# A gated recurrence worked in two pairs of heads, with its gates in eight PSUM banks and the adaLN parts around it in single steps

## The chip, the cores and the metric

The kernel runs on one core of one Trainium2 chip. Its time is the device time of one execution in microseconds. The profile is of one more execution, taken by the hardware profiler. Engines: PE (TensorE, matmuls), PEld (its weight loads), DVE (VectorE), ACT (ScalarE), POOL (GpSimd), SP (SyncE, which here only issues DMAs).

## The reference

A two-layer decoder trunk over 256 tokens of width 1024, all in float32. Each layer has a token mixer and then a mixture of experts, each with a residual. Each sub-layer's input is modulated by adaLN: a vector `c` times a weight gives shift, scale and gate. Layer 0 mixes with a convolution module; layer 1 with the gated recurrence below, which the change is about. The experts are top-1 of 4 groups, top-2 of 8 experts in it, each with three 2 MB weights.

```python
def rglru_block(h, wy, by, wx, bx, cw, cb, wa, ba, wi, bi, lam, wo, bo):
    y = jax.nn.gelu(h @ wy + by)
    u = causal_depthwise_conv(h @ wx + bx, cw, cb)          # 4 taps
    uh = u.reshape(bsz, s, LRU_HEADS, LRU_HEAD_DIM)         # 4 heads of 256
    r = sigmoid(einsum("bshi,hij->bshj", uh, wa) + ba)
    ig = sigmoid(einsum("bshi,hij->bshj", uh, wi) + bi)
    log_a = -LRU_C * r * softplus(-lam)
    a = exp(log_a)
    b_term = sqrt(-expm1(2.0 * log_a)) * (ig * u)
    hs = scan over time: hs[t] = a[t] * hs[t-1] + b_term[t]
    return (hs * y) @ wo + bo

# reference(), layer i
    mod = c_act @ ada_w[i] + ada_b[i]
    sh1, sc1, g1, sh2, sc2, g2 = split(mod, 6)              # parts 6*i to 6*i+5
    x = x + g1 * mixer(modulate(rmsnorm(x), sh1, sc1))
    x = x + g2 * hier_moe(modulate(rmsnorm(x), sh2, sc2))
# after both layers: parts 12 and 13 from fin_ada_w modulate the last norm
```

## The kernel before, in words

Everything is laid out with channels on the partitions: eight chunks of 128 channels by 256 tokens. The program is five instruction streams written out by hand, one for each engine (`sync`, `gpsimd`, `scalar`, `vector`, `tensor`), tied together by semaphores. Each engine works strictly in the order of its stream; a wait holds up everything behind it on that engine. Nothing is planned by a compiler: the order of the work around the change is the order of these lines.

*The recurrent mixer.* PE projects `h` with `wy` and `wx` (`proj_all`: the first half of the contraction for all eight output chunks, then the second half, chunk by chunk, into PSUM banks 0 to 3). DVE does the four-tap convolution into `u` (tile `C`, lines 1359 to 1371). PE then makes the gate products (L1742 to L1752), head by head: r and i gates of head h go into banks 2*(h mod 2) and the next one, so heads 2 and 3 wait until ACT has read heads 0 and 1 out (`rg_ready`). ACT (L788 to L799) takes for each head a Sigmoid of the r gate (into `Dd`) and of the i gate (into `vflat`, a view of `V`), and after two heads their `decay`: Tanh and Exp, alternating, each Exp waiting for its Tanh. POOL (L559 to L562) multiplies the i gate by `u`. DVE (L1375 to L1393) makes the argument of the root for all four heads, ACT takes four roots (L800 to L802), and DVE then does for each head a multiply, two scans over time and the products with `y`, which signal `hs_ready`, one for each chunk. The output projection (L1757) starts at the first of these. Its second half signals the output chunks in pairs; `out_proj` on DVE (L909) adds each with its gate to `X`, ACT squares it, and PE sums the squares (`mean_square`, L1471) for the next norm.

*The adaLN parts.* A part is a 4 MB weight times `c`. For parts 9 to 12, DVE does it as eight multiply-add steps of 1024 columns (`ada_steps`, L848; `ada_rows` takes all eight at once, `take` a few). PE then sums over the partitions (`ada_cols`, L1453), and ACT copies the 8 columns back (`ada_back`, L596); each column sum waits for the copy of the one before. Parts 9 to 11 accumulate in a piece of `side` called `spare`, part 12 in `V`. Part 13 is summed by PE alone (`ada_sum`, L1435), ahead of the routing's logits (`route`, L1585). Before the change all eight steps of part 11 stand between the convolution and the roots on DVE, and those of part 12 between the last state and the output; the column sum of part 11 stands behind the gates on PE, that of part 12 behind the output projection.

*The loads.* SP issues all weight loads in one order, on one queue, each group behind a wait. Expert weights are streamed in six phases through three ring pieces of `wbuf` (32 KB a partition, 4 MB in all, each). `guess` loads experts 0 to 3 for a phase before the routing is known, `guess_aside` loads phases 3 and 4 of these into `side` and `adabuf`, lane by lane. In layer 1 the ring pieces first hold the recurrence's three weights, and ring 0 also adaLN part 11; `side` holds the gate weights, `spare` and `H`. So each of these loads waits for the last reader (L475 to L490). After the routing, SP reads the table and issues the routed loads turn by turn (L433).

## Time and profile before

| | us |
|---|---|
| three runs | 1305.06, 1305.42, 1310.38 |
| median | 1305.42 |
| the profiled execution | 1307.04 |
| its span | 1305.3 |
| PE busy | 997.9 (76%) |
| DVE busy | 613.1 (47%) |
| ACT busy | 363.7 (28%) |
| POOL busy | 59.4 (5%) |

The span runs from the first to the last instruction that the profiler saw; the rest of the execution's time lies around it. An engine's share is a mean over very different stages: two stretches of streaming experts (about 204 to 675 us and 850 to 1285 us), with the mixers before them. A float32 matmul shows as two records, so that eight matmuls count x16. In a timeline, neighbouring instructions of one kind are merged; the bracket at the end tells how long the engine was idle before and what released it.

### The profile page before, as it was taken

To read this page: it belongs to the slowest core of one execution; us is meant where nothing else is said; L and a number is where in the kernel's file an instruction comes from. 1 tells how busy PE (TensorE), PEld (TensorE's weight loads), DVE (VectorE), ACT (ScalarE), POOL (GpSimd) and SP (SyncE) were. 2 spreads that over 40 slices of the span, in tenths; PEclk is the share of its full clock that TensorE was granted. 3 is DMA by queue.
4 is the path that set the end of the run, shared out by engine and by line. 5 is a ranking of instruction groups with operands and counts; after the bars stand their busy time and mean duration, and the time that the engine had idled before them with its cause. 6 is when DMAs were issued, how large, how long until landed. Compare 5 with 4: busy or idle time off the path is not lost.

```text
span 1305.3 us, 17729 instructions
## 1 busy us (share of the span) xinstructions
PE 997.9 (76%) x6356; PEld 549.1 (42%) x6356; DVE 613.1 (47%) x1035; ACT 363.7 (28%) x405; POOL 59.4 (5%) x85
## 2 busy tenths in 40 slices
PE   6999899667767766786779978988575666757766
PEld 4786786523312221231237867844231212213324
DVE  2684767344434423444442697563243334244443
ACT  2203322313222212332223251323232222223232
POOL 0000200000000000000000650020000000000000
PEclk8899979978877877878989998898798878878989
DMA  9949966998997999989999987667989999999992
GB/s 349 304 171 379 363 258 243 422 417 337 422 422 306 396 422 420 396 331 404 422 417 398 409 323 300 258 271 325 423 327 420 422 403 422 422 422 422 422 422 87
DMA packets 88437, 473.12 MB, mean 362 GB/s; under 512 B 11560, under 2 KB 22344, under 8 KB 41544
## 3 DMA queue, kind: packets, MB, share of 16 engines
q1 hardware_dynamic: 87800, 472.29, 89.6%
q8 instruction: 28, 0.46, 0.1%
q10 hardware_dynamic: 592, 0.23, 0.1%
q14 instruction: 17, 0.14, 0.0%
HBM read 565.82 MB, written 1.05 MB: 434 GB/s over the span
## 4 chain that ended last, share of the span: by engine, by line
DMA 38%; PE 36%; DVE 14%; SPq 5%; issue 3%; ACT 2%; DVEq 1%; ACTq 0%
DMA wbuf<-in_moe_w_up 15%; DMA wbuf<-in_moe_w_down 15%; PE ps L1667 11%; PE ps L1707 7%; PE ps L1486 4%; DVE wbuf L1283 3%; DVE wbuf L1286 3%; DMA wbuf<-in_moe_w_gate 3%; SPq L433 3%; PE ps L1499 2%; DMA adabuf<-in_ada_w 2%; PE ps L1647 2%; SPq L471 2%; DMA wbuf<-in_ada_w 1%; DVE side L865 1%
## 5 line engine op out<-in xcount | busy, mean ns | idle before, releaser
L1667 PE MATMUL ps<-wbuf,rowsum 128*32 128x512 f32 x2368 | 350.1, 751 | 208.1 <-DVE wbuf L1286 192.0
L703 ACT ACTIVATE wbuf<-wbuf 128x2048 f32 x102 | 194.7, 1912 | 456.6 <-DMA wbuf<-in_moe_w_up 215.9
L1667 PEld LDWEIGHTS ps<-wbuf,rowsum 128*32 128x32 f32 x2368 | 95.0, 152 | 459.0 <-DVE wbuf L1286 224.7
L1283 DVE COPY wbuf<-wbuf 128x2048 f32 x102 | 125.1, 1226 | 342.6 <-DMA wbuf<-in_moe_w_up 182.3
L1707 PE MATMUL ps<-wbuf,V 128*32 128x512 f32 x1152 | 145.0, 652 | 44.2 <-DVE wbuf L1286 44.2
L1286 DVE COPY wbuf<-wbuf 128x2048 f32 x102 | 125.2, 1227 | 15.0 <-DVE wbuf L1283 9.8
L1707 PEld LDWEIGHTS ps<-wbuf,V 128*32 128x32 f32 x1152 | 37.1, 118 | 141.4 <-issue 85.4
L1647 PE MATMUL ps<-sg,V 128*128 128x256 f32 x304 | 73.4, 385 | 2.7 <-DVE V L1328 2.7
L1647 PEld LDWEIGHTS ps<-sg,V 128*128 128x128 f32 x304 | 55.2, 191 | 25.7 <-issue 15.0
L1486 PE MATMUL ps<-side,wbuf 128*128 128x256 f32 x256 | 57.4, 388 | 0.8 <-ACT side L621 0.8
L1486 PEld LDWEIGHTS ps<-side,wbuf 128*128 128x128 f32 x256 | 49.9, 195 | 8.1 <-issue 1.0
L954 DVE SCALAR_TENSOR_TENSOR trio<-V,par,trio 128x256 f32<-128x256 f32 x120 | 50.9, 483 | 1.0
L1306 DVE TENSOR_TENSOR V<-V,ps 128x512 f32<-128x512 f32 x19 | 13.1, 688 | 77.5 <-PE ps L1667 77.4
L1228 DVE SCALAR_TENSOR_TENSOR rowsum<-iota,valid,trio 128x256 f32<-128x256 f32 x76 | 31.8, 480 | 35.4 <-issue 35.4
L733 ACT ACTIVATE V<-ps 128x512 f32<-128x512 f32 x19 | 11.3, 597 | 114.7 <-PE ps L1707 114.7
L1499 PE MATMUL ps<-trio,wbuf 128*128 128x256 f32 x128 | 31.6, 412 | 11.6 <-DVE trio L1393 8.4
L1690 PE MATMUL ps<-ident,V 128*128 128x128 f32 x152 | 37.0, 387 | 2.6 <-DVE V L1306 2.6
L1690 PEld LDWEIGHTS ps<-ident,V 128*128 128x128 f32 x152 | 36.9, 326 | 3.7 <-DVE V L1306 3.2
L1499 PEld LDWEIGHTS ps<-trio,wbuf 128*128 128x128 f32 x128 | 26.6, 209 | 16.8 <-issue 12.5
L1641 PEld LDWEIGHTS ps<-trio 128*128 128x128 f32 x128 | 30.9, 336 | 3.3 <-issue 3.3
L1641 PE MATMUL ps<-trio 128*128 128x256 f32 x128 | 32.1, 409 | 0.0
L551 POOL TENSOR_TENSOR sg<-trio 128x512 f32<-128x512 f32 x4 | 5.0, 1254 | 575.7 <-ACT trio L761 575.5
(344 smaller groups left out, 1007.4 us busy)
## 6 DMA issues: line engine op xcount, KB each, us to landing
wbuf<-in_moe_w_gate SPq DMA_DIRECT2D x152, 1024.0 KB
wbuf<-in_moe_w_up SPq DMA_DIRECT2D x144, 1024.0 KB
wbuf<-in_moe_w_down SPq DMA_DIRECT2D x144, 1024.0 KB
adabuf<-in_ada_w SPq DMA_DIRECT2D x18, 2048.0 KB, 13.2
wbuf<-in_ada_w SPq DMA_DIRECT2D x3, 4096.0 KB, 19.0
wbuf<-in_cm_w SPq DMA_DIRECT2D x8, 1024.0 KB, 12.5
side<-in_moe_w_up SPq DMA_DIRECT2D x8, 1024.0 KB, 8.6
adabuf<-in_moe_w_down SPq DMA_DIRECT2D x8, 1024.0 KB, 9.5
```

The lines of the kernel that those rows point to most:

```text
L433: sp.dma_start(dst(j), experts_src(l)[ph // 2][bass.ds(ids[j] * P, P), (ph % 2) * PIECE:(ph % 2 + 1) * PIECE], cond=(flags[j] > 0)).then_i ...
L703: a.activation(piece(l, i, ph, PIECE), piece(l, i, ph, own), ACT.Copy).then_inc(m.lane1, 1)
L954: ins = v.scalar_tensor_tensor(out=acc, in0=vconf[:, ch, k:k + T], scalar=pcol(dw_col(k, ch)), in1=acc, op0=ALU.mult, op1=ALU.add)
L1283: v.tensor_copy(piece(l, i, ph, 2 * PIECE), piece(l, i, ph, own[0])).then_inc(m.lane23, 1)
L1286: v.tensor_copy(piece(l, i, ph, 3 * PIECE), piece(l, i, ph, own[1])).then_inc(m.lane23, 1)
L1486: last = mm(ps[:, bank, off:off + T], w[:, k, col:col + P], src[:, k, :], start=(k == 0), stop=(k == DC - 1), **kw)
L1499: mm(ps[:, n // 2, (n % 2) * T:(n % 2 + 1) * T], w[:, k, n * P:(n + 1) * P], src[:, k, :], start=(k == 0 and n % 2 == 0), stop=False, **kw)
L1641: last = mm(ps[:, b, (k % 2) * T:(k % 2 + 1) * T], htok[:, a, k:D:DC], pick[half][:, a, :], start=(a == 0 and k % 2 == 0), stop=(a == TT - ...
L1647: last = mm(ps[:, ch // 2, (ch % 2) * T:(ch % 2 + 1) * T], dn[:, ch * P:(ch + 1) * P], scat[:, :], start=(first and ch % 2 == 0), stop=Fal ...
L1667: last = mm(ps[SLOTS * j:SLOTS * (j + 1), bank, :], xg[:, SLOTS * j:SLOTS * (j + 1), 4 * h + k], piece(l, i, ph, j * PIECE)[:, k * F:(k + ...
L1690: last = mm(ps[:, 4, k * P:(k + 1) * P], hid[:, k:F:FC], ident[:], start=True, stop=True, **kw)
L1707: last = mm(ps[SLOTS * j:SLOTS * (j + 1), 6 + n, :], hidT[:, 2 * h + k, SLOTS * j:SLOTS * (j + 1)], piece(l, i, 4 + h, j * PIECE)[:, k * D ...
```

## The change

The gates of each head get two banks of their own, 2h and 2h+1, so all eight banks are used and no gate waits for a bank's reader within the stretch (head 3 waits until part 9's columns have been copied out of bank 6). ACT works in two passes over a pair of heads: r gates and Tanhs of both, then the i gates, then four Exps, then two roots. The products i*u move from POOL to DVE. DVE does a pair to its states before the next pair. The output projection's first half, which writes banks 0 to 3 only, waits for the first pair's gates to be read; its second half waits for the others (`gates_read`). Part 10's column sum moves behind the gates and goes to bank 3. Part 11's eight steps are split three, three and two, before the first pair, between the pairs and behind them; part 12's are split two, two, two and two, before the output chunks and between them; part 11's column sum moves behind the output projection. On SP, the load of ring 0 moves behind that of the first two lanes of `side`, and the third lane behind ring 2's load.

```diff
@@ sync
             sp.wait_ge(ux_mm, DC // 2)
             guess(1, 1)
+            sp.wait_ge(gate_mm, HEADS)
+            guess_aside(1, 3, (0, 1))
             sp.wait_ge(ada_used, 2 * 11 + 2)
             guess(1, 0)
-            sp.wait_ge(gate_mm, HEADS)
-            guess_aside(1, 3, (0, 1))
-            sp.wait_ge(cols_mm, 12)
-            guess_aside(1, 3, (2,))
             ada_load(13)
             sp.wait_ge(o_mm, DC)
             guess(1, 2)
+            sp.wait_ge(cols_mm, 12)
+            guess_aside(1, 3, (2,))
             sp.wait_ge(ht_mm, 2)
             guess_aside(1, 3, (3,))
@@ gpsimd
-            for h in range(HEADS):
-                two = slice(2 * h, 2 * h + 2)
-                pool.wait_ge(rg_ready, 4 * (h + 1))
-                g.tensor_tensor(vflat[:, two, :], vflat[:, two, :], C[:, two, :], ALU.mult).then_inc(iu_ready, 1)
@@ scalar
-            ada_back(10)
...
-            for h in range(HEADS):
-                act.wait_ge(gate_mm, h + 1)
-                act.wait_ge(u_ready, DC)
...
-                if h == 1:
-                    decay(0)
-                    decay(1)
-            decay(2)
-            decay(3)
+            for pair in range(2):
+                heads = (2 * pair, 2 * pair + 1)
+                for h in heads:
+                    two = (2 * h, 2 * h + 1)
+                    act.wait_ge(gate_mm, h + 1)
+                    for j, n in enumerate(two):
+                        a.activation(Dd[:, n, :], ps[:, 2 * h, j * T:(j + 1) * T], ACT.Sigmoid,
+                                     bias=pcol(PAR_B["ba"] + n)).then_inc(rg_ready, 1)
+                    act.wait_ge(nk_ready, 1)
+                    act.wait_ge(rg_ready, 2 * h + 2)
+                    for n in two:
+                        a.activation(H[:, n, :], Dd[:, n, :], ACT.Tanh, scale=small[:, 2, n:n + 1]).then_inc(ta_ready, 1)
+                act.wait_ge(u_ready, DC)
+                for h in heads:
+                    for j in range(2):
+                        n = 2 * h + j
+                        a.activation(vflat[:, n, :], ps[:, 2 * h + 1, j * T:(j + 1) * T], ACT.Sigmoid,
+                                     bias=pcol(PAR_B["bi"] + n)).then_inc(ig_ready, 1)
+                act.wait_ge(ta_ready, 8 * pair + 4)
+                for n in range(4 * pair, 4 * pair + 4):
                     a.activation(Dd[:, n, :], Dd[:, n, :], ACT.Exp, scale=small[:, 2, n:n + 1]).then_inc(ta_ready, 1)
+                for h in heads:
+                    act.wait_ge(b2_ready, h + 1)
+                    a.activation(H[:, 2 * h:2 * h + 2, :], H[:, 2 * h:2 * h + 2, :], ACT.Sqrt, scale=-1.0).then_inc(b_ready, 1)
+                if pair == 0:
+                    ada_back(10, 3)
+            norm_squares(3)
             ada_back(11)
-            for h in range(HEADS):
-                act.wait_ge(b2_ready, h + 1)
-                a.activation(H[:, 2 * h:2 * h + 2, :], H[:, 2 * h:2 * h + 2, :], ACT.Sqrt, scale=-1.0).then_inc(b_ready, 1)
-            norm_squares(3)
             ada_back(12)
             norm_root(3)
@@ vector
-            ada_rows(11)
+            rows11, rows12 = ada_steps(11), ada_steps(12)
+            take(rows11, 3)
             dve.wait_ge(y_ready, DC // 2)
...
+            for pair in range(2):
+                heads = (2 * pair, 2 * pair + 1)
+                for h in heads:
+                    two = slice(2 * h, 2 * h + 2)
+                    dve.wait_ge(ta_ready, 8 * pair + 6 + 2 * (h % 2))
+                    link(v.tensor_tensor(sg[:, :, :], Dd[:, two, :], Dd[:, two, :], ALU.mult))
+                    v.scalar_tensor_tensor(out=H[:, two, :], in0=sg[:, :, :], scalar=1.0, in1=H[:, two, :], op0=ALU.add,
+                                           op1=ALU.mult).then_inc(b2_ready, 1)
+                    dve.wait_ge(b2_ready, h + 1)
+                inputs = {}
+                for h in heads:
+                    two = slice(2 * h, 2 * h + 2)
+                    dve.wait_ge(ig_ready, 2 * h + 2)
+                    inputs[h] = link.post(v.tensor_tensor(vflat[:, two, :], vflat[:, two, :], C[:, two, :], ALU.mult))
+                for h in heads:
+                    two = slice(2 * h, 2 * h + 2)
+                    t = H[:, two, :]
+                    dve.wait_ge(dve_link, inputs[h])
+                    dve.wait_ge(b_ready, h + 1)
+                    link(v.tensor_tensor(t, t, vflat[:, two, :], ALU.mult))
+                    states = [link.post(v.tensor_tensor_scan(vflat[:, n, :], Dd[:, n, :], H[:, n, :], 0.0, ALU.mult, ALU.add))
+                              for n in (2 * h, 2 * h + 1)]
...
+                if pair == 0:
+                    take(rows11, 3)
             dve.wait_ge(hs_ready, DC)
-            ada_rows(12)
+            take(rows11, 2)
             ada_bias(9, 10)
             norm_gain(3, PAR_A["n2"] + DC, 10)
-            out_proj(1, 8)
+            take(rows12, 2)
+            out_proj(1, 8, lambda: take(rows12, 2))
             norm_out(3)
@@ tensor
-            ada_cols(10)
             pe.wait_ge(s_wab, 32)
             for h in range(HEADS):
                 pe.wait_ge(u_ready, 2 * h + 2)
                 if h < 2:
                     pe.wait_ge(ux_ready, 4 * h + 4)
-                else:
-                    pe.wait_ge(rg_ready, 4 * (h - 1))
+                elif h == 3:
+                    pe.wait_ge(cols_ready, 10)
...
-                            last = mm(ps[:, 2 * (h % 2) + w, j * T:(j + 1) * T], wab[:, w, h, k, j * P:(j + 1) * P],
+                            last = mm(ps[:, 2 * h + w, j * T:(j + 1) * T], wab[:, w, h, k, j * P:(j + 1) * P],
                                       C[:, 2 * h + k, :], start=(k == 0), stop=(k == 1), **kw)
                 last.then_inc(gate_mm, 1)
+            pe.wait_ge(rg_ready, HEADS)
+            pe.wait_ge(ig_ready, HEADS)
+            ada_cols(10, 3)
+            pe.wait_ge(cols_ready, 11)
+            pe.wait_ge(s_wo, 16)
+
+            def gates_read():
+                pe.wait_ge(rg_ready, 2 * HEADS)
+                pe.wait_ge(ig_ready, 2 * HEADS)
+
+            proj_all(rgw[2], B, hs_ready, 0, o_mm, between=gates_read, after=lambda ch: mean_square(3, ch))
             ada_cols(11)
-            pe.wait_ge(s_wo, 16)
-            pe.wait_ge(rg_ready, 4 * HEADS)
-            proj_all(rgw[2], B, hs_ready, 0, o_mm, after=lambda ch: mean_square(3, ch))
             ada_cols(12)
```

## Rows read from the trace of the kernel before

**Rows 1.** The page's part 4: the chain's shares of the span by engine.
```profile
DMA 38%; PE 36%; DVE 14%; SPq 5%; issue 3%; ACT 2%; DVEq 1%; ACTq 0%
```

**Rows 2.** The chain that ended last, in order of time: start, us, what.
```profile
803.55 6.91 PE ps L1506 x32
...
819.13 0.50 DVE X L916
...
821.25 1.69 PE ps L1464 x16
...
823.19 3.64 PE ps L1449 x32
...
826.85 3.98 PE ps L1594 x32
...
874.60 19.93 DMA wbuf<-in_moe_w_gate
```

**Rows 3.** SP's timeline: start us, us, DMA issues, target<-source, count; waits between them included.
```profile
800.39 5.66 SPq L346 DMA_DIRECT2D adabuf<-in_fin_ada_w  x2
...
869.44 5.50 SPq L433 DMA_DIRECT2D wbuf<-in_moe_w_gate  x8
```

**Rows 4.** Windows of 5 us: busy PE, PEld, DVE, ACT, POOL; clock, DMA share, GB/s.
```profile
780.00:785.00 5.00, 0.00 (x0) 0.00 (x0) 4.79 (x7) 4.87 (x10) 0.14 (x1) 0.61 1.00 421
...
785.00:790.00 5.00, 2.27 (x5) 1.85 (x6) 4.70 (x10) 1.74 (x4) 0.00 (x0) 0.50 1.02 433
...
790.00:795.00 5.00, 5.00 (x22) 4.29 (x21) 4.93 (x11) 0.00 (x0) 0.00 (x0) 0.87 1.01 419
...
855.00:860.00 5.00, 5.00 (x52) 1.90 (x48) 4.23 (x23) 0.60 (x1) 0.00 (x0) 1.00 0.00 0
```

**Rows 5.** PE's timeline: start us, us, line, out<-in, shape, count, idle before.
```profile
767.46 8.81 PE L1751 MATMUL ps<-trio,side 128*128 128x256 f32 x32 [3.56 <-ACT V L791]
...
787.73 15.82 PE L1499 MATMUL ps<-trio,wbuf 128*128 128x256 f32 x64 [8.39 <-DVE trio L1393]
...
850.32 10.54 PE L1667 MATMUL ps<-wbuf,rowsum 128*32 128x512 f32 x96 [1.24 <-DVE rowsum L1126]
```

**Rows 6.** ACT's timeline, same columns as PE's.
```profile
765.75 0.47 ACT L789 ACTIVATE trio<-ps,par 128x256 f32<-128x256 f32 x1 [8.65 <-DVE trio L1366]
...
766.12 0.47 ACT L791 ACTIVATE V<-ps,par 128x256 f32<-128x256 f32 x1
...
769.18 1.28 ACT L782 ACT_TABLE_LOAD   x1
...
770.48 0.51 ACT L782 ACTIVATE trio<-trio,small 128x256 f32<-128x256 f32 x1
...
770.89 0.49 ACT L780 ACTIVATE side<-trio,small 128x256 f32<-128x256 f32 x1
...
783.26 1.28 ACT L802 ACT_TABLE_LOAD   x1
```

**Rows 7.** DVE's timeline, same columns.
```profile
756.22 3.11 DVE L1366 SCALAR_TENSOR_TENSOR trio<-V,par,trio 128x256 f32<-128x256 f32 x6
...
763.20 2.45 DVE L1366 SCALAR_TENSOR_TENSOR trio<-V,par,trio 128x256 f32<-128x256 f32 x6
...
782.17 0.69 DVE L1379 TENSOR_TENSOR sg<-trio 128x512 f32<-128x512 f32 x1
...
785.27 0.69 DVE L1388 TENSOR_TENSOR side<-side,V 128x512 f32<-128x512 f32 x1 [0.24 <-ACT side L802]
...
795.65 0.75 DVE L863 TENSOR_SCALAR V<-adabuf,small 128x1024 f32<-128x1024 f32 x1
...
796.43 9.21 DVE L865 SCALAR_TENSOR_TENSOR V<-adabuf,small,V 128x1024 f32<-128x1024 f32 x7
```

**Rows 8.** POOL's timeline, same columns.
```profile
767.39 3.58 POOL L562 TENSOR_TENSOR V<-V,trio 128x512 f32<-128x512 f32 x2 [7.28 <-ACT V L791]
```

**Rows 9.** The loads into `adabuf` from 700 to 830: issue to landing.
```profile
DMA to landing us min/median/max: 7.5/14.2/16.2
```

More of the change, by code:

```diff
@@ L772, in _ @@
                              bias=pcol(PAR_B["bx"] + n)).then_inc(ux_ready, 1)
-            ada_back(10)
-            def decay(h):
-                act.wait_ge(nk_ready, 1)
-                act.wait_ge(rg_ready, 4 * h + 4)
-                for n in (2 * h, 2 * h + 1):
-                    a.activation(H[:, n, :], Dd[:, n, :], ACT.Tanh, scale=small[:, 2, n:n + 1]).then_inc(ta_ready, 1)
-                    act.wait_ge(ta_ready, 2 * n + 1)
-                    a.activation(Dd[:, n, :], Dd[:, n, :], ACT.Exp, scale=small[:, 2, n:n + 1]).then_inc(ta_ready, 1)
@@ L1383, in _ @@
[L1383 to L1393 removed]
+            for pair in range(2):
[20 more added lines that the diff above has]
+                              for n in (2 * h, 2 * h + 1)]
+                    for n in (2 * h, 2 * h + 1):
+                        dve.wait_ge(dve_link, states[n % 2])
+                        v.tensor_tensor(B[:, n, :], B[:, n, :], vflat[:, n, :], ALU.mult).then_inc(hs_ready, 1)
+                if pair == 0:
+                    take(rows11, 3)
```

28 lines of the change are left out of this document (2 added, 26 removed).

## The prediction, made before the result was known

> **What bounds the kernel now.** I read the shares of the chain first: DMA holds 38% of it and PE 36% [rows 1]. That is an average over two kinds of stage. The experts' loops stream weights; the second layer's mixer, which the change touches, lies between them. So the chain in order of time comes next [rows 2]. There it is PE from the second half of the output projection (803.55) on: the last mean square, adaLN part 12's column sum (1.69), part 13's sum (3.64) and the logits (3.98). DMA takes over only with the first routed expert loads, at 874.60. Those begin to be issued at 869.44 [rows 3], after the routing's table has been read, and the queue is empty before them (0 GB/s from 855 to 860, [rows 4]). So a microsecond won ahead of the routing starts the stream a microsecond earlier, and the stream stays as long as it is.
>
> Upstream of that PE waits: 3.56 us for a bank's reader ahead of the later gates, and 8.39 us for the first state ahead of the projection, which starts at 787.73 [rows 5]. The first product of the projection needs only heads 0 and 1, but the root's table is loaded at 783.26, when all four heads' Exps are done [rows 6], and DVE's first scan chain starts at 785.27 [rows 7].
>
> **The change, part by part.** All durations are of the profiled execution: span 1305.3, its own time 1307.04, 1.7 above the span. The median of the runs shown is 1305.42, 1.6 below that execution; a gain in the span is subtracted from the median.
>
> *Gates in eight banks.* The convolution on DVE is untouched and ends at 763.20 + 2.45 = 765.65 [rows 7]. The gate matmuls no longer wait for ACT to empty a bank. One head is 16 matmul records at 6.91/32 = 0.216 [rows 2], 3.45 us. Head 1 starts when its inputs are there (756.22 + 3.11 = 759.33, [rows 7]) and ends at 762.8; heads 2 and 3 end at about 769.6, against 767.46 + 8.81 = 776.3 before [rows 5]. ACT does the r gates and Tanhs of heads 0 and 1 before 765.65, in time in which it idled. Part 10's column sum (1.7) moves behind the gates, into PE's idle time from 769.6 to 771.4; its copy on ACT (0.2) lies between the pairs.
>
> *First pair.* ACT takes four i gates from 765.75 at 0.37 each [rows 6]: end 767.3. Exp's table load takes 1.28 + 0.02: 768.6. Four Exps at 0.41 each: 770.3. On DVE three steps of part 11 come first, 0.78 + 2 x 1.316 = 3.4 (1.316 is 9.21/7, [rows 7]), until 769.0. The first two Exps are there at 769.5; four DVE steps at 0.69 + 0.03 [rows 7] end at 772.4. Beside them ACT loads the root's table and takes the roots, the last at 773.1. The products i*u that POOL did (two of them 3.58, [rows 8]) are now on DVE, two at 0.70: 773.85. A head's multiply, two scans and two products take 2.57 (four of them 10.3, from 785.27 to 795.6, [rows 7]), and PE could start 2.46 after the multiply's start (785.27 to 787.73). So the first state is there at 776.3, and the pair ends at 779.0.
>
> *Second pair.* ACT goes on at 773.15: copy 0.2, Sigmoid load 1.3; per head two Sigmoids and two Tanhs, of which the first Tanh waits for the Sigmoid before it, 1.7 (three starts at 0.37 to 0.41 and one whole duration, 0.5, [rows 6]); four i gates 1.6, Exp load 1.3, two Exps 0.9: 782. DVE takes three more steps of part 11 (3.95) until 782.95, so DVE is the later one. Four steps (2.9), two products i*u (1.4), two heads (5.1): the last state at 792.4; the roots are hidden under them. Before, DVE ended at 795.6 with all of part 11 done; two steps of it are still to come.
>
> *Projection.* The first half is 64 records, 15.82 us in the trace of before [rows 5], 13.8 at 0.216 each; the 2.0 between them are the granted clock, 0.50 from 785 to 790 after the idle time (near the lower level, 1.2 GHz) and 0.87 from 790 to 795 [rows 4]. PE idles from 771.4 to 776.3 here, so I take 15.8 again: end 792.1. Bounds: 13.8 (no fall) and 27.7 (1.2 GHz throughout). The second half starts at 792.5, bound equally by PE and by DVE's last state, against 803.55: **-11.05**.
>
> *Behind it.* Parts 11 and 12 no longer run beside the first half alone. Two steps of 11 (2.6), two of 12 (2.1) and the small gains (0.45) end at 797.6; then twice an output pair (0.9) and two steps (2.63) follow. The output's last pair can be had at 792.5 + 15.56 = 808.05 (803.55 to 819.11 before, [rows 2]); DVE is free at about 808.3: **+0.3**. The last mean square ends 2.12 behind it, 810.4 (before 821.25). Part 11's column sum now stands between it and part 12's: 1.69 on PE, ACT's copy 0.19, handing over 0.06: **+1.95**. PE reaches part 13's sum at 814.3, against 823.19.
>
> *SP's queue.* The load of ring 0 (4 x 1 MB) waits for part 11, which is used up only at 795.1 now, and it stands in front of part 13's load. The second half of that load is issued when DVE has finished part 12, at 808.3; before, it was the end of the 5.66 us from 800.39 [rows 3]. A lone half of 2.1 MB landed 7.5 after its issue at best [rows 9], 5.0 of it transfer at 421 GB/s [rows 4]; I put 1.8 of the rest ahead of the transfer and 0.7 behind. The queue, then: ring 0's 4.19 MB from 796.9 to 806.9, part 13's halves to 811.9 and 816.9, landed by 817.5. Alone, the second half would land at 815.9, which nothing waits for. PE can start its sum (1.82) at 817.5 instead of 816.1: **+1.4**. It ends at 819.35, and the logits 3.98 later at 823.35, against 830.83.
>
> Of the other loads that move, the lane of `side` that now waits for part 11's column sum and stands behind ring 2's load is needed only when the first turn's first three phases are through, 860.9 before [rows 5] and some 853 now; by the same queue it lands at 830, the rings 0 to 2 by 827, and PE needs them from 842. Cover of 15 us and more; past it each microsecond costs one.
>
> *Sum.* -11.05 + 0.3 + 1.95 + 1.4 = -7.4, with the handing over -7.5. From the logits on everything is as before, shifted.
>
> One rule speaks against this edit. The trace has four table loads between 769 and 784.6, all 1.28; two stand in [rows 6], and the next activation starts 0.02 behind the load. After the change there are five, three of them between the pairs' Exps and one more ahead of the last roots. The Trainium skill, ScalarE: Activation LUTs, section "What ACT_TABLE_LOAD costs", gives 2.66 us for a switch, load and drain together, and its section "Table sets: the hidden batching unit" advises to do all of one set before the next, which this edit undoes. By that figure the five switches would cost an estimated 6.9 us more than their loads, and the gain would be that of (b) below; the rows with their 0.02 disagree, and the sum goes by the rows.
>
> **The rivals.**
> (a) *Part 13 has landed in time.* The +1.4 is missing: gain 8.9, 1296.5. For it: the margin is one transfer's start. Against: the loads fill the queue without a gap.
> (b) *ACT ends the second pair.* If each table switch cost a second load's time (1.3), four of them would bring the second pair's first two Exps from 782 to 787.2, the root's table would be there at 790.6 (Exps done at 788.0, 2.6 more), and the last state at 796.8. -11.05 becomes -6.7, the gain 3.1, 1302.3. For it: the order by function sets is broken up, and ACT's r gates and Tanhs now wait for each other. Against: [rows 6]. The Trainium skill's rule on table sets would act in this way.
> (c) *Hidden anyway.* If ring 0's later load pushed the first turn's weights past their use, the shift would be swallowed: 1305. For it: DMA leads the chain [rows 1]. Against: the queue runs empty before the routed loads [rows 4].
> (d) *Slower: PE stays at half clock.* The projection is cut into bursts that wait for states. If PE after the idle time kept 1.2 GHz for both halves, the first would end at 776.3 + 27.7 = 804.0, 11.5 behind the 792.5, and the second would take 13.8 more: 25.3, less the gain of 7.5 a loss of 17.8, 1323. It decides once more than 15 us of work beyond those counted run at half clock. For it: 0.50 from 785 to 790 after idling. Against: the clock came back while PE was busy in the same stretch [rows 4].
>
> **How the numbers follow.** Forecast as summed, 1297.9: 0.50. (a) 0.20, (b) 0.14, (c) 0.10, (d) 0.06. The forecast's own spread is some 1.5 us either way (pitches on ACT, a handover more or less). Within 0.5%, 6.5 us, a change cannot be told from none; that line is 1298.9. Four fifths of the forecast and all of (a) lie below it: 0.60 faster. The rest of the forecast with (b) and (c), 0.34, is within it; (d) gives 0.06 slower. The range leaves out (d) and most of (c): below it reaches 1294, (a) with the 2.0 of the clock not lost; above it takes in (b) with another microsecond, 1303.5.
>
> **What would show it.** In the profile after: the first half of the projection starting near 776 and the second near 792.5; five table loads in the stretch, the next activation right behind each; DVE's steps of part 12 between the output pairs; two column sums in a row ahead of part 13's sum, and a short gap of PE within that sum, released by its load; the first routed load issued near 862. A second half that starts after 796, a granted clock under 0.8 in it, or PE waiting for a ring in the first turn makes the prediction wrong.

## The result, and the profile after

The kernel after takes 1297.02 us (median of five runs, 1294.12 to 1298.60); the kernel before took 1305.06 beside it (five runs, 1302.71 to 1310.38). The ratio is 0.9936, with a 95% interval of 0.9909 to 0.9964: 8.0 us less, against the 7.5 that were forecast. The profiled execution took 1295.96, with a span of 1294.2.

Not all of the 11.1 us between the two spans come from the change. The convolution of the mixer, which no edit touches, ends at 761.9 here and at 765.65 in [rows 7]. Over all fourteen profiles it ends somewhere from 758.2 to 766.6, so that each execution brings its own difference of some us out of the stages ahead. I therefore compare times from the end of the convolution. From there to the end of the span it is 539.65 us before and 532.3 after: **7.35 us less**. Up to the routing the mark is the copy of the logits, which DVE takes out of PSUM as soon as PE has them: 65.8 us behind the convolution before and 58.45 after.

DVE's timeline, the copy of the logits: before, after.

```profile
831.43 0.23 DVE L1032 COPY lg<-ps 128x72 f32<-128x72 f32 x1 [3.61 <-PE ps L1596]
```

```profile
820.34 0.23 DVE L1025 COPY lg<-ps 128x72 f32<-128x72 f32 x1 [5.00 <-PE ps L1598]
```

DVE's timeline after (start us, us, line, operation, out<-in, count, idle before): the convolution's last steps, the first pair's root argument, part 11's steps between the pairs, the last state, part 12's last steps, the output's last pair.

```profile
759.44 2.45 DVE L1359 SCALAR_TENSOR_TENSOR trio<-V,par,trio 128x256 f32<-128x256 f32 x6
...
765.84 0.69 DVE L1373 TENSOR_TENSOR sg<-trio 128x512 f32<-128x512 f32 x1 [0.65 <-ACT trio L789]
...
775.08 3.92 DVE L858 SCALAR_TENSOR_TENSOR side<-wbuf,small,side 128x1024 f32<-128x1024 f32 x3
...
787.63 0.73 DVE L1392 TENSOR_TENSOR trio<-trio,V 128x256 f32<-128x256 f32 x2
...
801.08 2.60 DVE L858 SCALAR_TENSOR_TENSOR V<-adabuf,small,V 128x1024 f32<-128x1024 f32 x2
804.38 0.88 DVE L909 SCALAR_TENSOR_TENSOR X<-ps,mod,X 128x256 f32<-128x256 f32 x2 [0.70 <-PE ps L1508]
```

The first root argument starts 3.9 us behind the convolution. The last state ends at 788.36, 26.5 behind it. The output's last pair waits 0.70 for PE (releaser in the bracket), not for the steps of part 12 ahead of it.

PE's timeline after: the gates of heads 1 to 3 in one piece, part 10's column sum, the projection's first half.

```profile
755.62 10.63 PE L1752 MATMUL ps<-trio,side 128*128 128x256 f32 x48 [0.23 <-DVE trio L1359]
766.08 1.84 PE L1466 MATMUL ps<-ones,side 128*128 128x1 f32 x16
772.41 16.22 PE L1501 MATMUL ps<-trio,wbuf 128*128 128x256 f32 x64 [4.49 <-DVE trio L1392]
```

The first half starts 15.3 us earlier than in [rows 5], 11.6 of it against the convolution's end, after 4.49 idle, and takes 16.22.

ACT's timeline after: the first pair's Exp load and the four Exps.

```profile
763.51 1.28 ACT L789 ACT_TABLE_LOAD   x1
764.80 1.71 ACT L789 ACTIVATE trio<-trio,small 128x256 f32<-128x256 f32 x4
```

SP's timeline after: ring 0's load, part 13's load (two, with the wait between), the first routed load. Against the convolution's end the routed load is issued at 96.4 us, 7.4 earlier than in [rows 3].

```profile
791.03 2.03 SPq L362 DMA_DIRECT2D wbuf<-in_moe_w_gate  x4
796.85 7.23 SPq L347 DMA_DIRECT2D adabuf<-in_fin_ada_w  x2
...
858.30 5.50 SPq L434 DMA_DIRECT2D wbuf<-in_moe_w_gate  x8
```

The chain in order of time (start us, us, what), in the places of [rows 2]: second half of the projection, part 11's and part 12's column sums, part 13's sum, logits.

```profile
788.64 7.01 PE ps L1508 x32
...
806.50 1.69 PE ps L1466 x16
...
808.53 1.93 PE ps L1466 x16
...
810.72 5.34 PE ps L1451 x32
816.05 3.69 PE ps L1596 x32
```

Windows of the same tail (busy PE, PEld, DVE, ACT, POOL; granted clock, DMA share, GB/s).

```profile
808.00:810.00 2.00, 1.64 (x16) 1.59 (x15) 0.00 (x0) 0.18 (x1) 0.00 (x0) 1.00 1.03 410
811.00:814.00 3.00, 3.00 (x20) 0.52 (x16) 2.91 (x3) 0.39 (x2) 0.00 (x0) 0.50 1.04 419
814.00:816.00 2.00, 2.00 (x21) 0.43 (x17) 1.35 (x3) 2.00 (x5) 0.00 (x0) 0.91 1.04 434
```

Here is what the forecast did not have. Part 13's sum takes 5.34 instead of 3.64 [rows 2], and the granted clock in it is 0.50 (the lower level, 1.2 GHz) from 811 to 814. The sum runs in one piece: the short gap that the prediction expected in it is not there. The experiments are mostly about this.

### The profile page after: what moved, and what is told of

It is laid out like the page before. It is cut to its first block, busy times and chain, and to the rows that moved or that the text cites. A ratio compares the mean times of both kernels' runs of the same rounds, so it can differ in the third digit from the quotient of the medians.

```text
span 1294.2 us, 17728 instructions
## 1 busy us (share of the span) xinstructions
PE 1000.2 (77%) x6356; PEld 546.0 (42%) x6356; DVE 611.1 (47%) x1039; ACT 365.2 (28%) x406; POOL 52.6 (4%) x81
## 4 chain that ended last, share of the span: by engine, by line
DMA 38%; PE 37%; DVE 14%; SPq 5%; issue 2%; ACT 1%; DVEq 1%; ACTq 0%
DMA wbuf<-in_moe_w_up 15%; DMA wbuf<-in_moe_w_down 15%; PE ps L1669 11%; PE ps L1709 7%; PE ps L1488 4%; DVE wbuf L1276 3%; DVE wbuf L1279 3%; DMA wbuf<-in_moe_w_gate 3%; SPq L434 3%; PE ps L1501 2%; DMA adabuf<-in_ada_w 2%; PE ps L1649 2%; SPq L472 2%; DMA wbuf<-in_ada_w 1%; PE ps L1451 1%
## 5 line engine op out<-in xcount | busy, mean ns | idle before, releaser
L1669 PE MATMUL ps<-wbuf,rowsum 128*32 128x512 f32 x2368 | 353.7, 758 | 203.8 <-DVE wbuf L1279 190.3
L1488 PE MATMUL ps<-side,wbuf 128*128 128x256 f32 x256 | 57.2, 387 | 1.1 <-ACT side L617 1.1
L1501 PE MATMUL ps<-side,wbuf 128*128 128x256 f32 x128 | 28.1, 380 | 2.1 <-ACT side L617 2.1
```

Source lines behind the costliest of these rows:

```text
L1488: last = mm(ps[:, bank, off:off + T], w[:, k, col:col + P], src[:, k, :], start=(k == 0), stop=(k == DC - 1), **kw)
L1501: mm(ps[:, n // 2, (n % 2) * T:(n % 2 + 1) * T], w[:, k, n * P:(n + 1) * P], src[:, k, :], start=(k == 0 and n % 2 == 0), stop=False, **kw)
L1669: last = mm(ps[SLOTS * j:SLOTS * (j + 1), bank, :], xg[:, SLOTS * j:SLOTS * (j + 1), 4 * h + k], piece(l, i, ph, j * PIECE)[:, k * F:(k + ...
```

## The experiments

Each is compared with the kernel after; the table has the places in us behind the end of the convolution, from one profile each, and the medians of the timed runs with the ratio to the kernel before that ran beside them. The medians of the kernel before beside them were 1303.07 to 1306.09, so a median of one row and one of another may differ by some 3 us without an edit; the ratios are the fairer comparison.

| kernel | second half starts | part 13's sum: start, length | copy of the logits | end of the span | median us | ratio to before (95%) |
|---|---|---|---|---|---|---|
| before | 37.7 | 57.5, 3.64 | 65.8 | 539.65 | 1305.06 | |
| before_again | 39.3 | 59.1, 3.64 | 68.7 | 540.9 | | |
| after | 26.6 | 48.8, 5.34 | 58.45 | 532.3 | 1297.02 | 0.9936 (0.9909 to 0.9964) |
| after_again | 26.9 | 49.05, 5.34 | 58.7 | 532.2 | | |
| all_states_first | 42.25 | 64.4, 5.21 | 73.9 | 547.5 | 1314.33 | 1.0068 (1.0045 to 1.0092) |
| part11_whole | 33.0 | 56.8, 6.58 | 68.8 | 542.6 | 1303.80 | 0.9976 (0.9960 to 0.9993) |
| iu_on_pool | 27.3 | 50.5, 5.79 | 60.6 | 535.1 | 1299.79 | 0.9943 (0.9924 to 0.9963) |
| pe_kept_busy | 26.6 | 48.8, 5.31 | 58.4 | 531.2 | 1292.36 | 0.9916 (0.9884 to 0.9948) |
| part13_ahead | 27.0 | 49.1, 5.34 | 58.7 | 532.1 | 1297.41 | 0.9927 (0.9899 to 0.9955) |
| cols11_inside | 26.6 | 48.3, 5.4 | 58.05 | 533.1 | 1296.49 | 0.9933 (0.9910 to 0.9956) |
| inside_and_ahead | 26.6 | 48.3, 5.32 | 57.9 | 530.7 | 1296.04 | 0.9934 (0.9911 to 0.9957) |
| tail_shorter | 26.6 | 48.0, 5.34 | 57.6 | 531.6 | 1294.65 | 0.9921 (0.9893 to 0.9948) |
| wide_sums | 26.6 | 48.0, 3.64 | 56.2 | 531.5 | 1294.62 | 0.9915 (0.9890 to 0.9940) |
| before_cols11_behind | 37.45 | 59.5, 5.18 | 69.0 | 541.9 | 1307.48 | 1.0026 (1.0008 to 1.0043) |

**all_states_first: is it the overlap, and does it reach the end?**

```diff
+            pe.wait_ge(hs_ready, DC)
             proj_all(rgw[2], B, hs_ready, 0, o_mm, between=gates_read, ...)
```

> The kernel after, with PE waiting for all eight chunks of states before the first half of the output projection; nothing else is changed. My theory: the gain is the overlap of that first half with the second pair. The first half would start at 788.4 instead of 772.4 and end at about 804.4, 15.8 us later than in the kernel after; part 13 has then landed in time (-1.7). 14 us above the kernel after: 1311, so 6 us above the kernel before. Rival 1 (hidden anyway): the expert stream sets the end, and most of this is swallowed: under 1303. Rival 2 (the gain comes from the shorter chain of ACT and DVE, not from the overlap): about 1300, still faster than before.

PE's timeline: the two halves.

```profile
785.78 15.70 PE L1501 MATMUL ps<-trio,wbuf 128*128 128x256 f32 x64 [20.78 <-DVE trio L1392]
801.32 4.05 PE L1508 MATMUL ps<-trio,wbuf 128*128 128x256 f32 x18
```

The first half starts at 26.7 behind the convolution and the second at 42.25, 15.6 later than in the kernel after. The logits are 15.4 later and the end of the span 15.2 later: nearly all of a delay ahead of the routing is at the end. So the expert stream hides next to nothing, and without any overlap the rest of the change is slower than the kernel before, by 0.68%. Expected were 14; the 1.7 that I took off for part 13 were not there. The medians differ by 17.3; what the further 2 us are is not shown, and the profiled execution is the shortest of its eight. The run takes away more than the change added, as the kernel before had an overlap of its own: its first half started 7.9 us ahead of DVE's last state (787.73 [rows 5], 795.6 [rows 7]), in the kernel after 16.0. Of the 11.6 us by which the first half starts earlier, 8.1 are more overlap and 3.5 the last state, which comes at 26.5 instead of 30.0.

**part11_whole: what the single steps of part 11 are worth.**

```diff
-            take(rows11, 3)
+            take(rows11, 8)
             dve.wait_ge(y_ready, DC // 2)
...
-                if pair == 0:
-                    take(rows11, 3)
             dve.wait_ge(hs_ready, DC)
-            take(rows11, 2)
```

> The kernel after, with all eight steps of part 11 ahead of the first pair on DVE, as in the kernel before, instead of three, three and two. My theory: the first pair's roots start 6 us later (765.8 to 771.8), so does the projection's first half, which ends at 794.6 instead of 788.6; DVE's last state comes only 2 us later, as the three steps between the pairs are gone, so PE bounds it. Ring 0's load starts at 772 and leaves the queue early, so part 13 is not waited for (-1.7). Sum +4.3: 1301.3. Rival: DVE's last state is what bounds the second half (PE at full clock makes up for it): +2.0 - 1.7, 1297.3, no difference from the kernel after.

PE's timeline: first half, part 12's column sum, part 13's sum.

```profile
778.25 16.65 PE L1498 MATMUL ps<-trio,wbuf 128*128 128x256 f32 x64 [10.48 <-DVE trio L1392]
...
814.69 3.55 PE L1463 MATMUL ps<-ones,V 128*128 128x1 f32 x16 [0.36 <-ACT modraw L594]
818.50 6.58 PE L1448 MATMUL ps<-adabuf,cb 128*32 128x512 f32 x32 [0.27 <-ACT modraw L594]
```

The first half starts 6.0 later and the second 6.4 later, with no wait of PE between them, so PE bounds it when the first pair is late. DVE's last state was expected 2 later and came 5.0 later, as DVE waited 2.86 for the second pair's Exps; it was still there in time. But the logits are 10.3 later, not 4.3: part 12's column sum took 3.55 instead of 1.92 and part 13's sum 6.58, as the clock fell earlier than in the kernel after and was 0.50 through most of both. The medians differ by 6.8, and the profiled execution is the longest of its ten. The part that belongs to the step is the 6.4; what the tail adds is not the same in every execution.

**iu_on_pool: who does i*u.**

POOL gets its four products back, behind `x_bias`; DVE leaves out its own and waits for POOL's semaphore.

```diff
             x_bias(1, 8, PAR_B["bo"])
+            for h in range(HEADS):
+                two = slice(2 * h, 2 * h + 2)
+                pool.wait_ge(ig_ready, 2 * h + 2)
+                g.tensor_tensor(vflat[:, two, :], vflat[:, two, :], C[:, two, :], ALU.mult).then_inc(iu_ready, 1)
...
-                    inputs[h] = link.post(v.tensor_tensor(vflat[:, two, :], vflat[:, two, :], C[:, two, :], ALU.mult))
...
-                    dve.wait_ge(dve_link, inputs[h])
+                    dve.wait_ge(iu_ready, h + 1)
```

> The kernel after, with the four products of i gate and u back on POOL, each behind its own head's i gates. My theory: moving them to DVE is worth next to nothing. DVE saves 1.3 us a pair, POOL needs 1.8 for each product and ends before DVE asks for it, but DVE's steps beside POOL's get slower, by some 0.7 us for each POOL instruction (8 steps of part 11 took 11.76 us beside POOL's products in the kernel before, 9.99 without). First pair -0.5, second pair +0.1: within 0.7 us of the kernel after, 1296.5. Rival 1: the removal of POOL's work is a good part of the gain: slower by 2 us or more, 1299. Rival 2: DVE is the bound and the products cost it their whole time: faster by 2.6, 1294.4.

DVE's timeline: part 11's steps ahead of the first pair, the first root argument, the steps between the pairs. POOL's timeline: its products beside the last of these.

```profile
762.61 3.49 DVE L862 SCALAR_TENSOR_TENSOR side<-wbuf,small,side 128x1024 f32<-128x1024 f32 x2
766.13 1.64 DVE L1377 TENSOR_TENSOR sg<-trio 128x512 f32<-128x512 f32 x1
...
775.11 5.80 DVE L862 SCALAR_TENSOR_TENSOR side<-wbuf,small,side 128x1024 f32<-128x1024 f32 x3
```

```profile
776.36 3.48 POOL L562 TENSOR_TENSOR V<-V,trio 128x512 f32<-128x512 f32 x2 [9.13 <-ACT V L789]
```

The three steps of part 11 take 5.80 beside POOL's two products (3.48), 3.92 without them in the kernel after. That is more than the 1.3 saved, so the last state and the second half come 0.7 later. In the first pair two steps take 3.49 instead of 2.60 and the first root argument 1.64 instead of 0.69, which uses up what is saved there: the first half starts at 10.5 in both. So POOL's four products cost DVE 3.7 us, against 2.6 for doing them itself. The rest of the 2.1 at the logits is again clock (part 12's sum 2.89, part 13's sum 5.79). At the end of the span it is 2.8, and so do the medians differ, but the ratios to the kernel before differ by less than 1 us and their intervals overlap. What is shown for the move is the 0.7, the edge of my theory; the 2 us of rival 1 are not shown to belong to it. The Trainium skill says why such two can collide: SBUF — State Buffer, section "Who interferes with whom", has a DVE instruction with two SBUF inputs contend with a GpSimd instruction that reads SBUF, since its second input comes through the shared interface. The steps have both inputs in SBUF, and the trace agrees: 1.93 on average for one of the three steps beside POOL, 1.31 alone.

**pe_kept_busy: who bounds the second half.**

```diff
             ada_cols(10, 3)
+            pe.wait_ge(s_wo, 16)
+            for i in range(9):
+                mm(ps[:, 0, 0:T], rgw[2][:, 0, 0:P], C[:, 0, :], start=True, stop=True, **kw)
             pe.wait_ge(cols_ready, 11)
-            pe.wait_ge(s_wo, 16)
```

> The kernel after, with nine additional 128x256 matmuls (3.9 us, their result is overwritten) in PE's idle time ahead of the projection's first half. My theory: the granted clock stays up, the first half takes 13.8 to 14.2 us instead of 16.2 and ends 2 us earlier, but the second half still starts 26.5 us after the convolution's end (26.6 in the kernel after), since DVE's last state comes then: no difference, 1297. Rival 1: PE's low clock alone sets the second half's start: 24.7, and the time 2 us lower, 1295. Rival 2: the clock falls in the 2 us of waiting that arise, and the second half is longer: 1299.

PE's timeline: the nine additional matmuls, the first half, the second half with its wait.

```profile
764.12 4.13 PE L1760 MATMUL ps<-trio,wbuf 128*128 128x256 f32 x18
768.75 14.05 PE L1501 MATMUL ps<-trio,wbuf 128*128 128x256 f32 x64 [0.50 <-DVE trio L1392]
784.83 7.14 PE L1508 MATMUL ps<-trio,wbuf 128*128 128x256 f32 x32 [2.03 <-DVE trio L1392]
```

The first half takes 14.05 instead of 16.22 and then PE waits 2.03 for DVE's last state; the second half starts at 26.6, as before, and the logits at 58.4. So the lower clock in the first half costs nothing, and in the kernel after PE and DVE bound the second half equally (PE does not wait there, and without its low clock it waits for DVE). The median of 1292.36 is of four runs and comes with an early end of the convolution (758.2 in the profile); its interval overlaps that of the kernel after, and the stretch up to the logits shows no gain. The end of the span is 1.1 earlier, which that stretch does not explain.

**part13_ahead: is part 13's sum long because of its load?**

```diff
-            guess(1, 0)
             ada_load(13)
+            guess(1, 0)
```

> The kernel after, with SP's load of part 13 put ahead of the load of ring 0 (both waits stay). My theory: in the kernel after, PE's sum of part 13 takes 5.34 us instead of 3.64 because the second half of its load lies behind ring 0's 4 MB in the queue; ahead of it, that half lands some 7.5 us after its issue at 804, at 811, before it is asked for at 812.5. Sum 3.65 us, time 1.6 us below the kernel after: 1295.4. Ring 0 lands at about 820 and is asked for at 837, which costs nothing. Rival 1: the sum is long because the second half is issued late and PE's clock is low (0.66 from 810 to 815): no difference, 1297.0, and the sum stays above 5 us. Rival 2: the ring loads, now later, are late for the first turn: slower, 1299 or more, with PE waiting for a ring.

Part 13's sum on PE; what PE and its weight loads waited for at the tile `adabuf` in this stretch (us, times); windows of 1 us.

```profile
813.22 5.34 PE L1451 MATMUL ps<-adabuf,cb 128*32 128x512 f32 x32 [0.27 <-ACT modraw L594]
```

```profile
its engine sat idle before it (us, times) until:
  issue: 3.2, 6
  ACT modraw L594: 0.6, 2
```

```profile
812.00:813.00 1.00, 0.95 (x9) 0.87 (x8) 0.00 (x0) 0.01 (x1) 0.00 (x0) 1.00 1.10 455
...
814.00:815.00 1.00, 1.00 (x8) 0.21 (x4) 1.00 (x1) 0.00 (x0) 0.00 (x0) 0.50 1.07 451
815.00:816.00 1.00, 1.00 (x12) 0.26 (x8) 0.96 (x3) 0.00 (x0) 0.00 (x0) 0.50 1.02 426
```

No wait for the load is left (in the kernel after the weight loads waited 1.5 for it), and the sum still takes 5.34, at clock 0.50. Rival 1 was right for this sum: with the load there, the lower clock alone makes it as long, and the expected 1295.4 was missed.

**before_cols11_behind: one part of the change alone, in the kernel before.**

ACT's copy of it moves behind `norm_squares(3)`, SP's wait for it and the third lane behind ring 2's load; on PE:

```diff
-            ada_cols(11)
             pe.wait_ge(s_wo, 16)
             pe.wait_ge(rg_ready, 4 * HEADS)
             proj_all(rgw[2], B, hs_ready, 0, o_mm, after=lambda ch: mean_square(3, ch))
+            ada_cols(11)
             ada_cols(12)
```

> The kernel before, with one part of the change alone: part 11's column sum on PE and its copy on ACT moved behind the output projection, in front of part 12's (and SP's wait for it, with the third lane of side, behind ring 2's load, so that part 13's load is not held up). My theory: two column sums in a row lower the clock also here: +1.95 for the sum and the handover, and part 13's sum 5.3 instead of 3.64: from the end of the convolution to the copy of the logits 69.4 instead of 65.8, time +3.7, 1309.4. Rival 1: only the sum and the handover count, and the long sum of part 13 in the kernel after has another cause: 67.7, 1307.6. Rival 2: the expert stream hides it: 1305.7.

PE's timeline: the two column sums and part 13's sum.

```profile
816.78 1.84 PE L1464 MATMUL ps<-ones,side 128*128 128x1 f32 x16
818.98 1.92 PE L1464 MATMUL ps<-ones,V 128*128 128x1 f32 x16 [0.36 <-ACT modraw L598]
821.17 5.18 PE L1449 MATMUL ps<-adabuf,cb 128*32 128x512 f32 x32 [0.27 <-ACT modraw L598]
```

The same picture as in the kernel after: 2.2 from one column sum to the next, then a sum of 5.18. The logits are 3.2 later than in the first profile of the kernel before, near the 3.6 of my theory, and the ratio is 1.0026 (1.0008 to 1.0043), 3.4 us; the medians (1307.48 and 1306.09) differ by 1.4. The second profile of the kernel before, below, weakens this: there the logits came at 68.7, as a fall of the clock in them cost time. Counted from the start of the second half, the logits take 31.55 us here, 28.0 in the one profile of before and 29.4 in the other. So this edit alone costs 2.2 to 3.5 us, by the profile it is held against, without any load in the way; the forecast put 3.35 on its two terms (1.95 + 1.4).

**cols11_inside and inside_and_ahead: taking the second column sum away.** The diff is that of cols11_inside; inside_and_ahead has the edit of part13_ahead besides.

```diff
+            def square_or_cols(ch):
+                mean_square(3, ch)
+                if ch == 3:
+                    ada_cols(11)
+
-            proj_all(rgw[2], B, hs_ready, 0, o_mm, between=gates_read, after=lambda ch: mean_square(3, ch))
-            ada_cols(11)
+            proj_all(rgw[2], B, hs_ready, 0, o_mm, between=gates_read, after=square_or_cols)
             ada_cols(12)
```

> The kernel after, with part 11's column sum inside the output projection's second half (behind the squares of chunks 2 and 3) instead of behind it. The last experiments left this theory: part 13's sum takes 5.3 us, also where its load has landed in time, because the granted clock of PE falls to 0.50 after two column sums in a row with a handover between them. One column sum alone, as in the kernel before, should leave the clock up. The 1.7 us of the sum move into a stretch that PE bounds, so they are not saved; saved are a handover (0.3) and the lower clock (1.7): from the end of the convolution to the copy of the logits 56.5 us instead of 58.45, time 1295; part 13's sum 3.65 to 4.0 us. Rival 1: the clock falls anyway (the projection's end or part 12's sum is enough): 58.1, and the sum stays above 5. Rival 2: sixteen one-column matmuls inside the projection lower the clock there: its last output pair later by 3 us or more, 60 or more.

> The kernel after with two of the earlier edits together: part 11's column sum inside the projection and part 13's load ahead of ring 0's. Each of them alone left about 58 us from the end of the convolution to the copy of the logits (58.05 and 58.7; 58.45 in the kernel after): with the load ahead, part 13's sum ran at half clock (5.34 us), and with the column sum inside, the clock stayed up and PE waited 1.6 us for the load. My theory: two limits of about the same size lie on top of each other, so only both edits together give the time back: part 13's sum 3.65 us without a gap, 56.5 us, time 1295. Rival: the clock's fall does not hang on where the column sum stands but comes and goes with the moment: the sum takes 5.3 us again, 58.0, 1296.5.

PE's timeline of cols11_inside: part 12's column sum, part 13's sum in two halves.

```profile
810.93 1.84 PE L1466 MATMUL ps<-ones,V 128*128 128x1 f32 x16
813.03 1.92 PE L1451 MATMUL ps<-adabuf,cb 128*32 128x512 f32 x16 [0.27 <-ACT modraw L594]
816.54 1.92 PE L1451 MATMUL ps<-adabuf,cb 128*32 128x512 f32 x16 [1.58 <-DMA adabuf<-in_fin_ada_w]
```

PE's timeline of inside_and_ahead: part 13's sum.

```profile
812.67 5.32 PE L1451 MATMUL ps<-adabuf,cb 128*32 128x512 f32 x32 [0.27 <-ACT modraw L594]
```

In cols11_inside the clock stayed up, each half of the sum took 1.92, and PE waited 1.58 us between them for part 13's load, which my expectation did not have (58.05 instead of 56.5). So the queue's term of the forecast exists, at about its size; in the kernel after the lower clock lies on top of it. In inside_and_ahead the load is there in time, and the sum takes 5.32 again at the lower clock, although only one column sum stands ahead. The theory of the two sums in a row fell with that: the second expectation of 56.5 was missed too (57.9), and the rival was right.

**tail_shorter and wide_sums: a better version, and the clock once more.** tail_shorter is inside_and_ahead with part 12's column sum in bank 5, no copy waited for ahead of part 13's sum, and ACT's root ahead of that copy. wide_sums besides makes the column sums of parts 11 and 12 64 columns wide (`wide`), and ACT copies every 64th column; the last two lines of the diff are its own.

```diff
-            ada_cols(12)
+            ada_cols(12, 5)
...
-            ada_back(12)
             norm_root(3)
+            ada_back(12, 5)
...
-                    last = mm(ps[:, bank, ch:ch + 1], rows[:, ch * P:(ch + 1) * P], by, start=True, stop=True, **kw)
+                    last = mm(ps[:, bank, ch * wide:(ch + 1) * wide], rows[:, ch * P:(ch + 1) * P], by, start=True, stop=True, **kw)
```

> Meant to be faster than both kernels: the kernel with part 11's column sum inside the projection, and besides part 12's column sum in bank 5, so that part 13's sum follows without waiting for ACT's copy; ACT's root ahead of that copy; part 13's load ahead of ring 0's. My theory: from the end of the convolution to the copy of the logits 44.6 + 1.7 for the last square, then 1.75 + 3.64 + 3.7 + 0.6: 56.0 us instead of 58.45, time 1294.6. Rival 1: part 13's second half is not there in time (it is issued at 41.9 and lands some 7.5 later, and the sum would ask at 49.8): 56.5 to 57. Rival 2: the clock falls as in the kernel after: 57.5 or more.

> The kernel tail_shorter, in which the clock fell (part 13's sum 5.34 us, 57.6 us from the convolution's end to the copy of the logits), with the column sums of parts 11 and 12 made 64 columns wide instead of one (the other 63 are copies nobody reads). A matmul record of one column took 0.105 us, paced by its weight load, and one of 256 columns 0.216, so 64 columns should cost no time. My theory: the clock falls after stretches in which PE streams single columns; with wider ones it stays up: part 13's sum 3.65 us, 56.0 us, time 1294.4, below both kernels. Rival 1: the width does not matter: 5.3 us, 57.6, 1296. Rival 2: wider sums cost time themselves: more than 1.9 us for one.

PE's timeline of tail_shorter: part 12's column sum and part 13's sum.

```profile
804.74 1.84 PE L1466 MATMUL ps<-ones,V 128*128 128x1 f32 x16
806.51 5.34 PE L1451 MATMUL ps<-adabuf,cb 128*32 128x512 f32 x32
```

PE's timeline of wide_sums: the same, and the transposes behind the logits.

```profile
812.82 1.89 PE L1466 MATMUL ps<-ones,V 128*128 128x64 f32 x16
814.65 3.64 PE L1451 MATMUL ps<-adabuf,cb 128*32 128x512 f32 x32
...
822.73 6.79 PE L1605 MATMUL ps<-ident,side 128*128 128x128 f32 x32
```

tail_shorter saved the handover, but the clock fell in it too (5.34), as its rival 2 said: the logits came at 57.6, not 56.0. That its median (1294.65) is the expected 1294.6 is chance. In wide_sums the sum took 3.64 and the logits came at 56.2, as expected (56.0), with 1.89 for a wide column sum. But the transposes behind the logits took 6.79 here, and PE went on 6.63 behind their start, against 5.69 in the kernel after, where they took 5.46. At the end of the span only 0.8 of the 2.2 us are left. Both are faster than the kernel before, by 0.79% and 0.85%, and have the lowest medians of the versions that shorten the tail; their intervals overlap with that of the kernel after, so that they beat it is not shown. Whether the width kept the clock up or the fall merely came later is open, after one profile.

**after_again and before_again: both kernels once more, unchanged.**

> The kernel after, unchanged, one more profile. If the fall of the clock in part 13's sum belongs to the order of the work, the sum takes 5.3 us again, 58.4 us from the convolution's end to the copy of the logits. If it comes and goes from execution to execution, the sum may take 3.6 us or, with the wait for its load, two halves with a gap (5.1).

> The kernel before, unchanged, one more profile. If the stretch that I compare belongs to the program and not to the execution, it takes 65.8 us again from the end of the convolution to the copy of the logits (539.6 from there to the end of the span), and part 13's sum 3.64 at full clock. If the clock's fall comes and goes, the sum may take 5.2 here, and part of what I read as the effect of an edit is chance. The time ahead of the stretch should differ, by some us, as it has done in all profiles.

After: 58.7 to the logits, 5.34 for the sum, 532.2 to the end, the same as the first time within 0.25 us. The transposes took 3.84 instead of 5.46, but PE then waited 1.85 for DVE instead of 0.23: a fall of the clock there cost nothing. Before: not the same. PE's timeline of before_again: the gates of heads 2 and 3, the logits.

```profile
760.19 9.91 PE L1751 MATMUL ps<-trio,side 128*128 128x256 f32 x32 [3.90 <-ACT V L791]
...
821.12 4.89 PE L1594 MATMUL ps<-wgr,side 128*128 128x36 f32 x32
```

Its windows of 2 us around the logits.

```profile
821.00:823.00 2.00, 1.97 (x20) 1.91 (x16) 1.08 (x2) 2.00 (x5) 0.00 (x0) 1.00 1.01 426
823.00:825.00 2.00, 2.00 (x15) 2.00 (x14) 0.00 (x0) 2.00 (x4) 0.00 (x0) 0.70 1.02 418
825.00:827.00 2.00, 2.00 (x10) 1.86 (x10) 0.00 (x0) 0.34 (x1) 0.00 (x0) 0.50 0.04 8
```

Here the gates of heads 2 and 3 took 9.91 (8.81 in [rows 5]) and the logits 4.89 (3.98 in [rows 2]), the latter at a clock that fell at 823, behind part 13's sum; the second half of the projection started 1.5 later. The end of the span is 540.9 behind the convolution, 1.3 more than in the first profile. So a fall of the clock in the tail belongs to the kernel before as well; what differs is the place at which it comes, and with it the price. The change's gain from the convolution to the end is 7.3 to 8.8 by these four profiles; the 8.0 of the medians and the 7.5 of the forecast lie in it.

## Why the prediction was right, and where it was not

Against the end of the convolution:

| step | forecast | measured |
|---|---|---|
| projection's first half starts | 10.65 | 10.5 |
| its length | 15.8 | 16.2 |
| last state on DVE | 26.75 | 26.5 |
| second half earlier by | 11.05 | 11.1 |
| output's last pair late by | 0.3 | 0 |
| part 11's column sum and handover | 1.95 | 2.0, and 0.2 more in part 12's |
| part 13's sum longer by | 1.4 | 1.7 |
| logits | 3.98 | 3.69 |
| sum at the logits | -7.5 | -7.3 |

The start of the first half, both bounds of the second half and their being equal held, and part11_whole (PE late), pe_kept_busy (DVE late) and all_states_first (the overlap) show them by their cause. That what is won or lost ahead of the routing reaches the end held within 0.4 us in 15.6 (all_states_first), so rival (c) is out; (d) is out with the granted clock of 1.00 from 788 to 805, in the second half; and the gain of rival (a) does not show where its condition, the load in time, was made (part13_ahead). The table switches cost 1.28 each, five of them now; at four the next activation starts at most 0.02 behind the load, at the fifth ACT waits 0.39 for DVE. So rival (b) is out. The 2.66 us for a switch that the Trainium skill gives (ScalarE: Activation LUTs, "What ACT_TABLE_LOAD costs") do not show in this trace.

One step failed: the paragraph on SP's queue, the term of +1.4. It said that part 13's sum waits for the load behind ring 0's. The size came out near (1.7), the reason only in part, and that is luck. A wait of that size exists (1.58 in cols11_inside), but in the kernel after PE streams part 13 at 1.2 GHz, which costs 1.7 by itself, and with the load in time (part13_ahead) the sum is as long as before. The mistake in the working was to take 3.64 for the sum and 1.69 for the column sum from the kernel before, in which the clock stayed up there, and to carry them over to another order of work: in the execution of [rows 2] it fell later, in the transposes (0.50 from 833 to 835). The forecast counted a fall of the clock after PE's long idle time, in the first half, where it cost nothing, and none in the tail, where PE is the chain.

Two smaller ones: the steps of part 12 between the output pairs are free (DVE was ready 0.70 ahead of PE, not 0.3 behind), and the move of i*u to DVE, entered as 2.8 us of added work in the two pairs, is a small gain, since POOL's products cost DVE's steps 3.7 (iu_on_pool; 0.7 at the second half). The forecast had priced these steps as they are without POOL, so its sum held that gain without naming it. That the sum came out within 0.2 us is partly luck: four terms were off by 0.2 to 0.3, two each way.

What stays open: what decides where the clock falls in the tail. One or two column sums, the handover and the load were each changed; of the twelve profiles with part 11's column sum behind or inside the projection it was down in part 13's sum in ten, and not in cols11_inside and wide_sums; in both profiles of the kernel before it fell behind that sum. The runs were made on several chips, so what belongs to the order of the work, to the chip and to the single execution is not told apart.

## What to carry to other kernels

When a long product needs its inputs in two halves, bring the first half's inputs to the front through every engine, and put the side work into the waits that then remain; here 8.1 of the 11.6 us by which the product started earlier were overlap. Judge a change within a long program from the last instruction that it cannot have touched: the spread from ahead of it (8 us here) was as large as the effect. And when a delay has two causes of about one size lying on top of each other, removing either one shows little (part13_ahead nothing, cols11_inside 0.4 us at the logits); look at the wait and the clock of the same instructions before naming the cause.

## What the runs showed of the hardware

PE's granted clock fell to 0.50 in a tail where PE was busy most of the time (1.64 of 2 us from 808 to 810, before it fell), after column sums of one-column matmuls; which of the work ahead brings it about is not shown. The two profiles of the kernel before had the fall at different work, in the transposes (before) and in the logits (before_again). The Trainium skill says of the matmuls at the lower clock at a kernel's start that their number is run-variable, differing between runs of the same kernel (TensorE: Matmul & The Clock Gate, "Part 1: The HAM clock gate"). That start is not what these runs look at; the place of a later fall in the tail did differ between the two profiles of before, while the two of after had it in the same sum, 5.34 us long in both. Sixteen records of 64 columns took as long as sixteen of one column (1.89 and 1.84).
